# Three-mixer transformer program: product-key layer in one stage with its search by pairs of heads, conditioning work moved, finer waits around attention

## The edit

- Product-key layer: projection, scores, search and experts are one stage. The queries are made by plain float32 matmuls, one weight block (two heads) at a time, and the scores of the two heads right behind. The keys arrive already turned. A search covers two heads of 128 tokens (a chunk of 32 picks); two chunks are searched ahead, the other six one step per pick. A gather waits for its chunk alone.
- Conditioning of half layer 1 moves into the delta-rule stage, that of half layer 2 into the norm stage behind the product-key layer.
- Projections with splitting: block 0 is multiplied as it is, and DVE starts with block 1.
- Dilated attention waits for the bias tables head by head, and a third of them is issued by ACT. The bias tables of NSA attention are loaded one stage earlier, and the stage that prepares NSA waits separately for gains, position rows and weights, turns four tiles first, and mixes its other turns with the compression.

```diff
# norm_stage
+        work = Conditioning(S, st, (extra,), (4, 5), 6) if extra is not None else None
...
+                if work:
+                    work.scalar(act)
...
+                if work:
+                    work.tensor(pe)
...
# project
-                    if not with_parts:
+                    if not with_parts or b == 0:
                         return nc.tensor.matmul(out, lhs_part(lhs, w), rhs_part(lhs, w), start=(k == 0), stop=(k == K - 1))
                     if fresh and k % (K // 2) == 0:
-                        pe.wait_ge(split_made, 2 * b + k // (K // 2) + 1)
-                        if b == 0:
+                        pe.wait_ge(split_made, 2 * b + k // (K // 2) - 1)
+                        if b == 1:
...
-                    split_block(0)
+                    split_block(1)
...
# plan_mix
     Conditioning.plan(S, 0)
+    Conditioning.plan(S, 1)
...
# deltanet
+                work.scalar(act, 0, 3)
                 act.wait_ge(s["gcum_copied"], 2)
                 link(act.activation(egc[:, :, :, :], gc[:, :, :, :], ACT.Exp))
                 for i, n in enumerate(SECOND):
                     act.wait_ge(s["rows_made"], n + 1)
                     act.activation(eg[:, i, :, :], bank(n), ACT.Exp).then_inc(s["state_rows"], 1)
+                work.scalar(act, 3)
...
+                work.tensor(pe, 0, 3)
...
+                work.tensor(pe, 3, 6)
+                pe.wait_ge(work.moved, 6)
...
# dilated_attention
-                for j in range(12):
-                    load_hankel(S, sp, hank[:, j, :], j, hank_in)
-                sp.wait_ge(hank_in, 12 * 16)
+                for h in range(NH):
+                    for g in range(2):
+                        load_hankel(S, sp, hank[:, g * NH + h, :], g * NH + h, hank_in[h])
+                for h in range(NH):
+                    sp.wait_ge(hank_in[h], 3 * 16)
...
+                    if a == 0:
+                        pe.wait_ge(hank_in[h], 3 * 16)
...
+                for h in range(NH):
+                    load_hankel(S, act, hank[:, 2 * NH + h, :], 2 * NH + h, hank_in[h])
...
# plan_peer
-    for n in range(1, 3):
-        Conditioning.plan(S, n)
-
-
-def peer_experts(S, qT, x2):
+    Conditioning.plan(S, 2)
...
# peer_experts, now peer_layer
+    PARTS, HEADS = 4, PH // 4
+    RA = 2 * HEADS
+    LOT = HEADS * TOPK
     N = NT * PICKS
-    OWN, BUFS = 6, 9
-    PER = 3
-    EXP = PER * 15 + 4
-    with Stage(S, "experts") as st:
-        keys = st.sb("sub_keys", [P, 4 * PH, P])
-        sk, skT = keys[:, 0:2 * PH, :], keys[:, 2 * PH:4 * PH, :]
-        cand = keys[:, 0:2 * PH, :].rearrange("p (r b) n -> p r (b n)", b=2)
-        sc = st.sb("scores", [P, NT * RA, P])
-        sv = st.sb("top_values", [P, NT, RA, TOPK])
+    BUFS = 9
+    PHASES, SHIFT = 21, 12
+    chunks = [(a, c) for a in range(NT) for c in range(PARTS)]
...
+                sp.dma_start(skT[:, :, :], S.dram["peer_keys_t"]).then_inc(keys_in, 16)
+                S.w.load(sp, S.w.taken + PARTS + SLOTS)
...
             def _(pool):
                 for t in range(N):
-                    if t % PICKS == 0:
-                        pool.wait_ge(chosen, t // PICKS + 1)
+                    if t % LOT == 0:
+                        pool.wait_ge(chosen, t // LOT + 1)
                     if t >= BUFS:
                         pool.wait_ge(summed, t - BUFS + 1)
-                    elif t == OWN:
-                        pool.wait_ge(scored, 8)
+                    elif t == BUFS - 1:
+                        pool.wait_ge(q_made, 2 * PARTS)
                     nc.gpsimd.indirect_dma_start(buffer(t), None, S.dram["peer_uv"],
                                                  bass.IndirectOffsetOnAxis(ap=experts[:, t:t + 1], axis=0)).then_inc(rows_in[t % BUFS], 16)
...
+                def queries(c):
+                    w = S.w.take(pe)
+                    for b in range(2):
+                        if c:
+                            pe.wait_ge(q_moved, 2 * (c - 1) + b + 1)
+                        for j in range(2):
+                            for k in range(KD):
+                                last = nc.tensor.matmul(S.ps[:, 4 + b, j * T:(j + 1) * T], w[:, k, (2 * b + j) * P:(2 * b + j + 1) * P], S.hT[:, k, :],
+                                                        start=(k == 0), stop=(k == KD - 1))
+                        last.then_inc(q_made, 1)
+
+                def score(c):
+                    if c == 0:
+                        pe.wait_ge(keys_in, 16)
+                    pe.wait_ge(q_moved, 2 * c + 2)
+                    for a in range(NT):
+                        if c:
+                            pe.wait_ge(stored, 2 * (c - 1) + a + 1)
+                        for j in range(RA):
+                            last = nc.tensor.matmul(S.ps[:, 6 + a, j * P:(j + 1) * P], qT[:, RA * c + j, a * P:(a + 1) * P], skT[:, RA * c + j, :],
+                                                    start=True, stop=True)
+                        last.then_inc(scored, 1)
+                for c in range(PARTS):
+                    queries(c)
+                    score(c)
+                    S.w.free(pe, q_made, 2 * c + 2)
...
+                def move(c):
+                    for b in range(2):
+                        act.wait_ge(q_made, 2 * c + b + 1)
+                        act.activation(qT[:, RA * c + 2 * b:RA * c + 2 * b + 2, :].rearrange("p r t -> p (r t)"), S.ps[:, 4 + b, :],
+                                       ACT.Copy).then_inc(q_moved, 1)
+                    for a in range(NT):
+                        act.wait_ge(scored, 2 * c + a + 1)
+                        act.activation(sc[:, a * 2 * PH + RA * c:a * 2 * PH + RA * (c + 1), :].rearrange("p r n -> p (r n)"), S.ps[:, 6 + a, :],
+                                       ACT.Copy).then_inc(stored, 1)
+
+                def exponent(m):
+                    act.wait_ge(shifted, m + 1)
+                    values = cv[:, HEADS * (m % 2):HEADS * (m % 2 + 1), :]
+                    act.activation(values, values, ACT.Exp).then_inc(exped, 1)
+                move(0)
                 exponent(0)
-                work.scalar(act, 7)
+                for c in range(1, PARTS):
+                    move(c)
+                exponent(1)
                 for t in range(N):
-                    if t == EXP:
-                        exponent(1)
+                    m, at = divmod(t, PHASES)
+                    if at == SHIFT + 1 and m + 2 < len(chunks):
+                        exponent(m + 2)
                     act.wait_ge(dotted, t + 1)
                     act.activation(act_of[:, t:t + 1], dots[:, t:t + 1], ACT.Gelu_apprx_tanh).then_inc(geared, 1)
...
+                def choose(m):
+
+                    a, c = chunks[m]
+                    dve.wait_ge(stored, 2 * c + a + 1)
+                    scores = sc[:, a * 2 * PH + RA * c:a * 2 * PH + RA * (c + 1), :]
+                    best = cv[:, HEADS * (m % 2):HEADS * (m % 2 + 1), :]
+                    yield from top16(scores, sv, si, RA)
...
+                    yield from top16(cand, best, ci, HEADS)
...
-                for _ in choose(0):
-                    pass
-                second = choose(1)
+                for m in range(2):
+                    for _ in choose(m):
+                        pass
+                later = (step for m in range(2, len(chunks)) for step in choose(m))
                 for t in range(N):
                     dve.wait_ge(rows_in[t % BUFS], 16 * (t // BUFS + 1))
                     nc.vector.scalar_tensor_tensor(u_rows(t), u_rows(t), 1.0, x2[:, t // PICKS, :], ALU.mult, ALU.mult,
                                                    accum_out=dots[:, t:t + 1]).then_inc(dotted, 1)
                     if t:
                         weigh(t - 1)
-                    if t % PER == PER - 1:
-                        next(second, None)
+                    next(later, None)
...
# run_peer
         norm_stage(S, S.col[:, COL_FFN:COL_FFN + KD], token_gain=S.dram["norm_ffn"], keep=x2)
-        with nc.sbuf_tensor("peer_q_t", [P, 2 * PH, T], F32) as qT:
-            units = []
-            for c in range(4):
-                units += [("feature", 0), ("feature", 2), "next"]
-            project(S, S.hT, units, *copy_units([qT[:, 2 * i:2 * i + 2, :] for i in range(8)]))
-            peer_experts(S, qT[:, :, :], x2)
-        norm_stage(S, None, token_gain=S.dram["norm_final"].rearrange("(l d) -> l d", l=1), keep=S.h, turn=False)
+        peer_layer(S, x2)
+    norm_stage(S, None, token_gain=S.dram["norm_final"].rearrange("(l d) -> l d", l=1), keep=S.h, turn=False, extra=2)
...
# nsa_prepare
+                for h in range(QH):
+                    load_hankel(S, sp, hank[:, h, :], 12 + h, hank_in)
+                sp.wait_ge(hank_in, QH * 16)
...
+                act.dma_start(pe_rows[:, :], S.dram["nsa_cmp_pe_2"].rearrange("l c b d -> (l c b) d")).then_inc(rows_in, 16)
```

(96 more changed lines are left out.)

131 lines of the change are left out of this document (56 added, 75 removed).

## The computation

```python
def peer_ffn(xn, w_q, sub_keys, expert_u, expert_v):        # 8 heads, 128 keys, top 16
    qh = (x2 @ w_q).reshape(t, PEER_HEADS, 2, PEER_QDIM // 2)
    scores = jnp.einsum('thcd,hckd->thck', qh, sub_keys)
    sv, si = lax.top_k(scores, PEER_TOPK)
    cand = sv[..., 0, :, None] + sv[..., 1, None, :]
    cv, ci = lax.top_k(cand.reshape(t, PEER_HEADS, PEER_TOPK * PEER_TOPK), PEER_TOPK)
    ...
    experts = (i1 * PEER_NKEYS + i2).reshape(t, PEER_HEADS * PEER_TOPK)
    gates = jax.nn.softmax(cv, axis=-1).reshape(t, PEER_HEADS * PEER_TOPK)
    ...
    act = jax.nn.gelu(jnp.einsum('tkd,td->tk', expert_u[eb], xb))
    return jnp.einsum('tk,tkd->td', act * gb, expert_v[eb])

# second block, for each of two layers and each of its two halves:
mod = jnp.einsum('bd,sde->sbe', jax.nn.silu(c), ada_w[layer]) + ada_b[layer][:, None, :]
shift, scale, gate = jnp.split(mod[i], 3, axis=-1)
h = rms_norm(x, norm_g[layer, i]) * (1.0 + scale[:, None, :]) + shift[:, None, :]
```

## Baseline

| what | value |
|---|---|
| time, median of 3 | 2922.7 us (2919.22 to 2923.98) |
| profiled execution | 2916.82 us, span 2915.0 us |
| mean granted PE clock | 0.903 |
| busy share: PE, DVE, ACT, POOL | 76%, 62%, 28%, 17% |
| window 690 to 790 us | DVE busy 73.94 us, DMA share 0.88 |
| window 790 to 1460 us | PE 504.76 us, DVE 441.11 us, DMA share 0.94, 391 GB/s |
| DVE: a dot product over 1,024 channels | 1225 ns |
| PE: 64 plain float32 matmul instructions of 512 columns (output projection) | 27.70 us |
| conditioning beside the convolution (six blocks) | its ACT copies at 120.11 to 142.71 us |

### Its profile

One profiled execution on the slowest core, in us unless ns is written; L12 is line 12 of the kernel. 1 busy time (PEld: TensorE's weight loads), 2 busy tenths in 40 slices (PEclk: granted clock), 3 DMA queues, 4 the chain that ended last, 5 costly groups with the idle time before them and its releaser, 6 DMA issues. The chain is left out here.

```text
span 2915.0 us, 29344 instructions
## 1 busy us (share of the span) xinstructions
PE 2223.5 (76%) x11384; PEld 1617.0 (55%) x11384; DVE 1819.0 (62%) x2515; ACT 820.2 (28%) x1053; POOL 483.7 (17%) x402
## 2 busy tenths in 40 slices
PE   3859788777677877777585885999958846499995
PEld 2758776556322222222274754777747744487774
DVE  3555653545787555555643545888857483588886
ACT  1111101101001000000101213777740230377774
POOL 0013000000245344434110000111000050000110
PEclk9879899888799999999887996999988978699998
DMA  4610250426999999999451014999973610499996
GB/s 149 219 47 1 88 203 32 144 100 215 403 419 421 422 422 421 421 421 421 164 164 44 1 54 137 384 398 399 395 283 116 232 58 30 146 373 395 393 399 228
DMA packets 235405, 711.50 MB, mean 244 GB/s; under 512 B 20431, under 2 KB 24903, under 8 KB 202339
## 3 DMA queue, kind: packets, MB, share of 16 engines
q1 hardware_dynamic: 185268, 394.91, 37.1%
q0 software_dynamic: 48960, 312.50, 26.1%
q10 hardware_dynamic: 1040, 2.23, 0.2%
HBM read 686.45 MB, written 23.14 MB: 243 GB/s over the span
## 5 line engine op out<-in xcount | busy, mean ns | idle before, releaser
L131 DVE TENSOR_TENSOR moe_weight_parts<-weight_ring,moe_weight_parts 128x2048 fp32r<-128x2048 f32 x228 | 512.2, 2288 | 96.1 <-ACT moe_weight_parts L2199 96.0
L2199 ACT ACTIVATE moe_weight_parts<-weight_ring 128x2048 fp32r<-128x2048 f32 x228 | 423.6, 1908 | 103.1 <-DMA weight_ring<-moe_w 101.7
L1422 PE MATMUL psum<-experts_uv_rows,experts_weight_diagonal 128*128 128x512 f32 x688 | 343.5, 625 | 108.6 <-DVE experts_weight_diagonal L1528 108.4
L1535 DVE SCALAR_TENSOR_TENSOR experts_uv_rows<-experts_uv_rows,peer_x 128x1024 f32<-128x1024 f32 x172 | 210.7, 1225 | 161.6 <-DMA experts_uv_rows<-peer_uv,experts_index 161.2
L1422 PEld LDWEIGHTS psum<-experts_uv_rows,experts_weight_diagonal 128*128 128x128 f32 x688 | 120.2, 193 | 330.8 <-DVE experts_weight_diagonal L1528 240.5
L137 PE MATMUL psum<-moe_weight_parts,moe_block_x_parts 128*128 128x512 f32 x608 | 245.8, 404 | 20.1 <-DVE moe_weight_parts L131 15.3
L1399 POOL DMA_INDIRECT experts_uv_rows<-peer_uv,experts_index x172 | 186.4, 1084 | 377.4 <-PE psum L1422 247.3
L139 PE MATMUL psum<-moe_weight_parts,moe_block_x_parts 128*128 128x512 f32 x608 | 239.6, 394 | 0.0
L138 PE MATMUL psum<-moe_weight_parts,moe_block_x_parts 128*128 128x512 f32 x608 | 239.5, 394 | 0.0
L1444 ACT ACTIVATE experts_gelu<-experts_dots 128x1 f32<-128x1 f32 x256 | 51.9, 203 | 598.3 <-DVE experts_uv_rows L1535 400.1
L137 PE MATMUL psum<-project_x_parts,project_weight_parts 128*128 128x256 f32 x544 | 160.6, 295 | 46.2 <-DVE project_weight_parts L131 46.2
(11 more groups left out here) (526 smaller groups left out, 4113.0 us busy)
## 6 DMA issues: line engine op xcount, KB each, us to landing
weight_ring<-moe_w SPq DMA_DIRECT2D x114, 2048.0 KB, 11.9
weight_ring<-ada_w SPq DMA_DIRECT2D x24, 2048.0 KB, 10.5
weight_ring<-w_in SPq DMA_DIRECT2D x17, 2048.0 KB, 9.3
moe_results<-moe_block_out POOLq DMA_DIRECT2D x38, 512.0 KB, 6.9
weight_ring<-hgrn_w_in SPq DMA_DIRECT2D x8, 2048.0 KB, 8.0
weight_ring<-nsa_w_in SPq DMA_DIRECT2D x5, 2048.0 KB, 26.3
weight_ring<-peer_wq SPq DMA_DIRECT2D x4, 2048.0 KB, 7.9
weight_ring<-w_out SPq DMA_DIRECT2D x2, 2048.0 KB, 7.9
```

The source lines that it names most:

```text
L131: return eng.tensor_tensor(out.bitcast(F32R), x, high, ALU.subtract)
L1422: last = nc.tensor.matmul(S.ps[:, 2 * a + c, :], diag[:, t % 4, :], v_rows(t)[:, c * BANK:(c + 1) * BANK], start=(i == 0), stop=(i == PICK ...
L1535: nc.vector.scalar_tensor_tensor(u_rows(t), u_rows(t), 1.0, x2[:, t // PICKS, :], ALU.mult, ALU.mult, accum_out=dots[:, t:t + 1]).then_inc ...
L2199: act.activation(half(m, h)[:, 0, :].bitcast(F32R), raw_half(m, h), ACT.Copy).then_inc(high_made, 1)
```

## Expected

Time was taken as a row of stages, the largest, the product-key layer, ending with its gathers. Terms -100 + 18 + 9 - 33 - 12 = -118 us gave 2804 us, range 2775 to 2835 us.

## Timing with the edit

The edit saved 4.1% of the run time.

The changed kernel takes 2806.6 us (median of 4 runs, 2802.48 to 2811.46) against 2923.3 us before (4 runs): ratio 0.9588, 95% interval 0.9559 to 0.9616, 117 us less. The profiled execution took 2802.48 us, its span is 2800.7 us.

What follows compares the result with a forecast made beforehand.

Steps and rivals of the forecast that it cites:

- Nothing makes a pick cheaper, only the start moves: Product-key layer: 256 picks at 2.48 us each stay at least 635 us; the change only moves when they start.
- The layer's gain, forecast 100 us: Product-key layer: from about 695 us some 247 picks at 2.48 us put the last dot near 1317, about 100 us less.
- The first gather, forecast for 657: Product-key layer: first query block 14 us, scores 3 us, shortened search; first gather at about 657 instead of 752.5 us.
- The search fits in between: Product-key layer: DVE has room for interleaved search, 1.0 us idle per pick against about 0.7 us per search step.
- the strongest counter-case: Product-key layer: search steps make picks DVE-bound at 3.0 us, +133 us, ending at 2938 us; slower by over 0.2%: chance 0.02.
- A quarter and 2 us: Product-key layer: the first chunk's search takes a quarter of the old 53.5 us search plus 2 us.
- Conditioning gives back 18 and 9 us: Moved conditioning costs +18 us in the norm stage behind the product-key layer and +9 us in the delta-rule stage.
- The attention waits, forecast 33 us: Both attentions: waits of 17.3 and 11.6 us nearly vanish, plus 6 of another 11.9 us; -33 us.
- The split start, forecast 12 us: Four projections start without splitting the first weight block: -3 us each, -12 us.

## Looking back

### Why the prediction held, and which sizes it missed

The main cause of the 117 us is that the product-key layer gets its gathers running earlier, at a rate that the DMA engines held before and hold still. The layer shrank from 813.5 to 726.9 us. The tenth gather, the first that needs a freed buffer, comes 90.6 instead of 160.0 us after the layer's start, and the rest takes 612.8 instead of 630.2 us. Some 12 of these 17 us go with the weight loads that no longer stand among the first gathers, as a variant without them, with gathers as late as before, took 618.1 us. With the whole first search ahead of the gathers and the queries in a stage of their own, but all else changed, the layer was 71.4 us longer again. Each of the two alone gave 46.7 and 25.7 us.

- **"Nothing makes a pick cheaper, only the start moves": right for a pick, not for the whole stretch.** From the tenth gather to the last it took 613 to 614 us in the changed kernel and in the four variants that search in the new order. It took 618 us in the two that search all eight heads first, and 630.2 us in the kernel before. That kernel issued three 2 MB weight blocks of the next projection among its first gathers, 15 us at 421 GB/s by estimate. The 5 us of the two variants were not tested; there the tenth gather is issued 15 us behind the first, while nine need 22 us at 2.49 us each, so rows of the first nine are probably still on their way. 246 intervals of 2.49 us are 128 rows of 8 KB at 421 GB/s. The Trainium skill, *DMA: Bandwidth & Descriptors* (Where 436 GB/s comes from), puts the ceiling of the SBUF ports at 435 GB/s; 421 GB/s is 97% of it. The same section lets memory bind at about 358 GB/s for loads from HBM; here 421 GB/s was held for some 500 us by one core, so the measurement decides.
- **The layer's gain, forecast 100 us, was 86.7: a term over-sized.** The sum let the gathers resume at about 695 us on the old timeline and 9 us pass from the last gather to the last dot. The tenth gather was at 683.8 us (701.8 on the old timeline, in which the layer starts 17.9 us later). PE was done with the last scores at 674.8 us, but was then idle for 5.03 us: the first dot began only at 676.2, when the exponential of the second chunk, queued on ACT behind the copies of the last queries and scores, was done. And from last gather to last dot it is 16 us. 7 and 7 us make the difference. The first gather, forecast for 657, came at 659.5 us on the old timeline.
- **The search fits in between: right.** A step in every pick left the gathers at full rate; the strongest counter-case (3.0 us a pick) never showed. Cutting the search in four has its price: the first chunk took 16.7 us where the old search of four times as much took 53.5, so four chunks would be 66.8 us. A quarter and 2 us, 15.4, had been put. Part of it are the passes: one over 2,048 elements takes 2.29 us and one over 512 takes 0.69 us, so four small ones cost 0.47 us more. The Trainium skill, *VectorE: DVE Perf Modes* (The TRN2 errata), gives (N+151)/0.96 ns for a float32 addition of two tensors of N elements; both durations agree with it.
- **Conditioning gives back 18 and 9 us: near.** It was 21.6 us in the final norm and 8.4 in the delta rule. That this was worth paying only shows in the runs: put back between scores and picks, it made the layer 64.7 us longer and the kernel 35 us slower. In the old order it was nearly hidden: with the queries and the whole first search ahead of the gathers again, but no conditioning in the layer, the layer took 798.9 us against 813.5 before. Its first gather came 141.3 us behind the layer's start, as before, so these 15 us lie behind it: 3.5 up to the tenth gather and 12 after it (618.1 against 630.2 us). They are what the conditioning and the loads pushed behind it can have cost there, less than the 30 us that it costs elsewhere. By this reckoning the move would not have paid alone; it pays because the search no longer covers it.
- **The attention waits, forecast 33 us: right in the sum, wrong in its parts.** With both attentions as before, the kernel took 32.1 us more, and by stages 29.7 us of it in NSA and 3.2 in dilated attention, where 6 had been put. Of the two NSA waits that should nearly vanish, the one for the bias tables did (17.3 us). The one for the weights only shrank from 11.6 to 7.3 us. A wait of PE for the normed channels on DVE, 9.2 us long, which the forecast did not name, is gone too in the changed kernel, which turns the tiles in another order. That these parts made up for each other is luck.
- **The split start, forecast 12 us: wrong by a factor of almost three.** With the first block split again the five projections took 10.1, 6.9, 6.0, 1.4 and 8.5 us more, 33 us. The prediction put 3 us for each of four such projections and showed no row for it; there are five. In the first projection PE starts 6 us earlier, and DVE splits one block less, which is what the first blocks wait for: the first block's result is moved at 65.98 instead of 74.92 us.
- **Not foreseen:** the first MoE stage was 7.3 us longer in the profile. The changed kernel measured again had 7.1 us more there still, so a difference of this size is spread and no effect of the change that can be told.

The forecast total, -118 us against -117 measured (-114 between the two profiles), came out because errors cancelled, and that closeness is luck: the layer over-sized by 13 us and the conditioning under-sized by 3 on one side, the projections under-sized by 21 on the other, with 8 us in the MoE stages between them. Whether the 15 us of conditioning in the old layer are all shared DMA time or partly PE time was not separated.

### What to carry to other kernels

When a stage is bound by gathers at the full DMA rate, look for what its first buffer reuse waits for, not for the first gather: what stands ahead of that point counts in full (here 69.3 of 86.7 us). Behind it, other loads on the same DMA engines are what to look for. Work that was hidden behind such a preamble stops being free when the preamble shrinks, so the two must move together. And a pipeline with a preparing step can start on unprepared data when another, dearer path needs no preparation.

### What the runs showed of the hardware

- Gathers of 128 rows of 8 KB, issued one by one from POOL, ran at 421 to 422 GB/s in every window from 690 to 1150 us, both where DVE was busy 67.05 of 70 us and where it was busy 88.86 of 150 us.
- The same 114 weight blocks of 2 MB landed in 11.9 us (median) in one profile of the changed kernel and 12.3 us in another, and the two MoE stages together took 12.9 us more with it; the time of a kernel with such stages says little about a change of 10 us elsewhere.
